# Copying an expert weight unit in DRAM with one transfer of 128 rows instead of four of 32

## What was changed

`copy_unit` issues the copy of one unit as a single transfer of 128 rows of 4096 elements, where it issued four transfers of 32 rows. Each transfer adds 16 to the semaphore `s_cv`, so the wait for all copies counts to 16 for each unit in place of 64. Which units are copied, and when, is unchanged.

```diff
             def copy_unit(d):
                 ex, j = CONV[d]
-                for q in range(4):
-                    e.dma_start(out=wb_d[d][32 * q:32 * q + 32, :], in_=wx_d[ex, j][32 * q:32 * q + 32, :]).then_inc(s_cv, 16)
+                e.dma_start(out=wb_d[d], in_=wx_d[ex, j]).then_inc(s_cv, 16)
...
-            e.wait_ge(s_cv, 64 * len(CONV))
+            e.wait_ge(s_cv, 16 * len(CONV))
```

## The program it belongs to

```python
def hierarchical_moe(h, w_rg, b_rg, w_re, b_re, w_g, w_u, w_d):
    ...
    def expert_block(args):
        xi, e = args
        return (jax.nn.silu(xi @ w_g[e]) * (xi @ w_u[e])) @ w_d[e]

    yb = lax.map(expert_block, (xb, blk_e)).reshape(P, D)
    ...

def reference(x, norm1_g, w_in, ...):
    for l in range(DEPTH):
        h = rms_norm(x, norm1_g[l])
        z = h @ w_in[l]
        ...
        x = x + (g_sgu * y_sgu + g_fox * y_fox) @ w_out[l]
        h2 = rms_norm(x, norm2_g[l])
        x = x + hierarchical_moe(h2, ...)
    return x
```

## Where the time went without the edit

| | |
|---|---|
| time, median of 3 runs | 2074.18 us (2072.07 to 2268.32) |
| the profiled execution: time, span | 2074.34 us, 2072.8 us |
| spans of the 8 cores | 2061.9 to 2072.8 us |
| PE busy | 1880.7 us (91% of the span) |
| DVE / ACT / POOL busy | 877.4 / 441.2 / 285.4 us |
| chain that ended last | PE 57%, DMA 38%, issue 3% |
| DMA queue q0 (GpSimd's) | 50576 packets, 319.98 MB, 93.0% |

### Profiler output for the unedited kernel

The page is one execution under the profiler, slowest core; times in us unless marked ns, Lnnn a source line. Parts: engine busy times, 40 slices in busy tenths (PEclk is TensorE's granted clock), DMA queues, the critical chain, the costliest instruction groups (busy, mean ns, idle before and its releaser), DMA issues.

```text
span 2072.8 us, 32791 instructions; the slowest of 8 cores (2061.9 to 2072.8 us)
## 1 busy us (share of the span) xinstructions
PE 1880.7 (91%) x12892; PEld 1026.0 (50%) x12892; DVE 877.4 (42%) x1345; ACT 441.2 (21%) x693; POOL 285.4 (14%) x564
## 2 busy tenths in 40 slices
PE   6999999889999999999979978889889889888886
PEld 3444444664444444444666555455455455455452
DVE  5721211220533023031555655556555555556555
ACT  6642026872120110100321011011011011011010
POOL 0122122211231111111101100111111101111110
PEclk9999999999999999999999999999999999999998
DMA  9999999999989999899999999999999999999996
GB/s 259 213 118 126 121 129 124 123 111 127 123 131 138 138 137 138 132 225 166 134 139 180 212 203 196 210 203 197 210 203 197 209 205 198 209 203 199 208 204 220
DMA packets 57351, 358.39 MB, mean 173 GB/s; under 512 B 10417, under 2 KB 10673, under 8 KB 24497
## 3 DMA queue, kind: packets, MB, share of 16 engines
q0 software_dynamic: 50576, 319.98, 93.0%
q1 hardware_dynamic: 6626, 36.31, 5.4%
HBM read 603.84 MB, written 72.35 MB: 326 GB/s over the span
## 4 chain that ended last, share of the span: by engine, by line
PE 57%; DMA 38%; issue 3%; DVE 1%; ACT 0%; DVEq 0%; POOLq 0%; SPq 0%; ACTq 0%
DMA arena<-wx 35%; PE ps L753 11%; PE ps L783 5%; PE ps L589 5%; PE ps L768 5%; PE ps L885 5%; PE ps L571 4%; PE ps L930 3%; PE ps L692 3%; PE ps L707 3%; PE ps L627 3%; PE ps L866 2%; PE ps L662 2%; PE ps L642 2%; DMA arena<-xo 1%
## 5 line engine op out<-in xcount | busy, mean ns | idle before, releaser
L1408 DVE TENSOR_TENSOR arena<-arena,ps 128x1024 f32<-128x1024 f32 x240 | 293.0, 1221 | 214.2 <-PE ps L930 213.7
L885 PE MATMUL ps<-arena 128*128 128x512 bf16 x1024 | 281.3, 402 | 107.6 <-DMA arena<-wx 105.1
L930 PE MATMUL ps<-arena 128*128 128x512 bf16 x960 | 265.6, 402 | 0.0
L866 PE MATMUL ps<-arena 128*128 128x128 bf16 x4096 | 243.0, 221 | 6.3 <-DVE arena L1390 3.3
L866 PEld LDWEIGHTS ps<-arena 128*128 128x128 bf16 x4096 | 235.0, 99 | 6.5 <-issue 6.5
L885 PEld LDWEIGHTS ps<-arena 128*128 128x128 bf16 x1024 | 100.3, 102 | 256.0 <-issue 161.0
L753 PE MATMUL ps<-arena 128*128 128x512 bf16 x1024 | 222.0, 379 | 0.0
L410 POOL DMA_DIRECT2D arena<-wx x131 | 69.7, 535 | 746.1 <-PE ps L917 380.8
L416 POOL DMA_DIRECT2D wb<-wx x244 | 119.0, 506 | 362.5 <-PE ps L783 89.9
L930 PEld LDWEIGHTS ps<-arena 128*128 128x128 bf16 x960 | 98.8, 103 | 128.1 <-issue 26.0
L753 PEld LDWEIGHTS ps<-arena 128*128 128x128 bf16 x1024 | 100.1, 98 | 120.1
(11 more groups left out here) (196 smaller groups left out, 1859.2 us busy)
## 6 DMA issues: line engine op xcount, KB each, us to landing
arena<-wx POOLq DMA_DIRECT2D x131, 1024.0 KB, 26.0
wb<-wx POOLq DMA_DIRECT2D x244, 256.0 KB, 26.8
arena<-wb POOLq DMA_DIRECT2D x61, 1024.0 KB, 26.8
arena<-wd POOLq DMA_DIRECT2D x104, 512.0 KB, 19.3
arena<-xo SPq DMA_DIRECT2D x16, 1024.0 KB, 18.8
arena<-xp SPq DMA_DIRECT2D x8, 1024.0 KB, 14.7
out<-arena SPq DMA_DIRECT2D x8, 1024.0 KB, 7.0
arena<-g2B SPq DMA_DIRECT2D x1, 1024.0 KB, 28.5
```

Source lines behind the costliest of these rows:

```text
L866: t = e.matmul(psG[:, cc * 128:(cc + 1) * 128], mT[:, c_, j * 128:(j + 1) * 128], Sm[:, j, :], start=(j == 0), stop=(j == 7))
L885: t = e.matmul(ps[:, bank, :], XeT[ex % 2][:, c_, :], w3[:, k, :], start=(c_ == 0), stop=(c_ == 15))
L930: t = e.matmul(ps[:, 2 * hf + nn, :], SgT[x % 8][:, j, :], Yb[x % 4][:, n * 512:(n + 1) * 512], start=(q == 0), stop=(q == 1))
L1408: e.tensor_tensor(out=x1[:, j, hf * 1024:(hf + 1) * 1024], in0=x1[:, j, hf * 1024:(hf + 1) * 1024], in1=psf(2 * hf, 2), op=ALU.add).then_i ...
```

## Forecast, written ahead of the run

The prediction took TensorE to bound the kernel while copies run and the stream of expert loads after about 1100 us. Removed issues lay off the path, so all terms summed to 0 us: 2073 us, range 2062 to 2095.

## Timing with the edit

Slower: a run takes 0.61% more time than it did.

The kernel takes 2084.96 us (median; before 2073.12 us beside it). The ratio is 1.0061, 95% interval 1.0041 to 1.0081: some 12 us slower, within 2%, but clear of the noise. I had forecast 2073 us.

What follows compares the result with a forecast made beforehand.

Steps and rivals of the forecast that it cites:

- GpSimd loses some 85 us of issuing: On GpSimd, 183 of 244 copy issues go, some 85 us; it sat idle 362.5 us ahead of them, so 0 us.
- the bytes, the queue and their order stay: In the copies' queue and the expert stream, nothing on the path is removed, so the sum is 0 us.
- The term put at nothing: Over the whole kernel, the summed effect of the change on the path: 0 us.
- TensorE bounds the dense part: While copies run, 86.9 to 1025.4 us, TensorE is the bound, waiting 1.3 us for dense weights; faster copies gain nothing.
- the expert part stays: After about 1100 us expert loads bound; all copies have landed and nothing leaves that stream: 0 us.
- The way to a slower kernel that was named: In the dense part, copies 20% slower, 127 us more, dense loads late, time about 2170 us; one chance in ten.

## Looking back

### Why the prediction was wrong

The forecast was 2073 us, no change; the kernel became 0.61% slower (0.41 to 0.81%), about 12 us. The time is within the range of 2062 to 2095 us, but a loss clear of the noise came where none was forecast, by a mechanism that the forecast did not have.

**The main cause.** One transfer of 128 rows whose two sides are contiguous is cut into 32 pieces of 32 KB written, where four of 32 rows gave 64 pieces of 16 KB. The packets that bring TensorE its instructions run on the same DMA engines and come late behind these pieces. In attention (from the end of the query/key projection to the first product of `u`), TensorE's waits with no data to wait for grew from 7.6 to 14.7 us (median of the cores, those over 0.7 us), the stage from 112.1 to 124.2 us, and every other stage stayed within 1 us. With the transfers left single but the rows of the target spread apart, so that each piece is one row of 8 KB, attention took 107.1 us and the kernel 0.9979 of the time of the kernel before. The time goes by the size of a piece, and neither by the size nor by the number of the transfers (the first and third row are of one chip, the others of a second one; ratios are to the kernel before on the same chip):

| copies | pieces of a copy, KB written each | waits over 0.7 us (sum, median of the cores), longest | attention | ratio to before |
|---|---|---|---|---|
| 1 x 128 rows (the change) | 32, 32 KB | 14.7 us, 5.6 us | 124.2 us | 1.0061 |
| 2 x 64 rows | 32, 32 KB | 14.9 us, 5.0 us | 122.8 us | 1.0056 |
| 4 x 32 rows (before) | 64, 16 KB | 7.6 us, 3.4 us | 112.1 us | 1 |
| 8 x 16 rows | 128, 8 KB | 3.9 us, 2.4 us | 106.8 us | 0.9979 |
| 1 x 128 rows, rows spread | 128, 8 KB | 3.7 us, 2.0 us | 107.1 us | 0.9979 |

The packet records of the stage say how long a piece takes: in the median 4.7 us for 32 KB, 2.3 us for 16 KB and 1.1 to 1.2 us for 8 KB. The longest waits are 5.6, 3.4 and 2.0 to 2.4 us.

Only attention suffers, for it runs through its instructions fastest while copies run: on core 0 before, 9 packets of 16 KB came on TensorE's instruction queue (q8) in its 108.8 us, and 9 in the 250 us from 600 us on. In the expert part they come more often than from 600 us on (49 in 840 us), but no copies run there, and the loads' 8 KB packets took 0.6 us (median).

That the wait is for instructions rests on three observations. The waits stand at the same places in the program on every core and in every kernel, some 107 products or a multiple of that apart. Each of the 243 waits over 0.7 us of this kind in attention, on eight cores in each of the eight kernels traced, ended 0.5 to 1.6 us after a packet of 16 KB named "instruction" had landed on q8; a core has only 9 or 10 of these packets in the stage, so a time picked at random would follow one that closely in about one case in ten. And with the ten copies that GpSimd issues during attention left out, the waits are there until the DMA engines fall idle (share 0.01) and gone from then on. What stays inferred is the standing in line itself: no record says when a packet was asked for, nor which engine carried it. The Trainium skill, "DMA: Bandwidth & Descriptors", section "Queues, rings and completion order", says that a DMA engine takes turns between its queues and drains a whole packet of one before it goes to the next. By that rule a fetch waits at least for the rest of the piece that its engine is moving; that the longest wait grows with the piece agrees.

**The clock adds to it.** The chain of core 0 after the change, around its wait of 3.97 us (start, us, what):

```profile
427.66 0.22 PE ps L641
...
428.09 3.97 issue
...
432.78 0.43 PE ps L641
```

The same product of 128 x 512 takes 0.22 us of the chain ahead of the wait and 0.43 us behind it: half speed, 1.2 in place of 2.4 GHz; the granted clock is 1.00 from 426 to 428 us and 0.50 from 432 to 434 us. The mean granted clock of the stage fell from 0.97 to 0.91 on this core, and its TensorE was busy 7.0 us longer for the same products. So of the 19.1 us that this core lost in attention, some 12 are idle and 7 are the lower clock. Core 0 lost more than most: by the mean of the eight cores attention grew by 10.4 us, 6.7 of them idle and 3.7 busy.

Point by point:

- That GpSimd loses some 85 us of issuing, none of it on the path: right. Its busy time fell by 87.6 us. With eight transfers for each copy it issues 488 times (236.6 us) and the kernel is faster, not slower.
- That the bytes, the queue and their order stay and nothing is removed from the path, so that the sum is 0 us: here the forecast failed. It counted the bytes and the issues of the copies and left out how the transfer is cut up, and who else waits at the DMA engines. The trace of before already had the signs: waits of TensorE for "issue" in attention (6.1 and 4.6 us at the two longest lines of the slowest core), packets of an instruction queue, and 64 rather than 128 data packets for a copy of 128 rows, which shows that neighbouring rows are joined. The term put at nothing was +12 us.
- That TensorE bounds the dense part, so that a change at the DMA engines gains or costs nothing while the dense weights come in time: too wide. Waits for dense weights stayed small (1.1 and 1.0 us, median of the cores), but the engine needs its instructions too.
- That the expert part stays: right, 944.7 and 944.5 us from the first to the last gather of tokens.
- The way to a slower kernel that was named, a rate of copying 20% lower that makes dense loads late and costs some 100 us, is not what happened: the DMA engines moved 124 GB/s in attention before and 123 GB/s after (core 0). It had the longer runs right as the thing that changes, and their victim wrong.

What stays open: with the ten copies of attention alone back in four transfers the kernel took 1.0018 (1.0008 to 1.0027) of the time of before; with the four ahead of them too, 1.0010 (0.9997 to 1.0022). The waits at the first two places of attention shrank from 4.8 to 3.8 us, as expected if single copies still in the queue had caused them, but the two times don't differ clearly.

### What to carry to other kernels

When background DMA keeps the engines full, look at the size of its pieces, not only at its bytes: here one transfer of 128 contiguous rows had pieces twice as long as one of 32 rows, and TensorE's instructions came late behind them. Look for it in a stage of many short instructions that shows "issue" waits at equal distances in the program; smaller pieces (fewer rows to a transfer, or a target whose rows do not join) gained 0.2% here where larger ones lost 0.6%. A difference between two kernels in the packets of a queue, less 16 for each transfer more or fewer, is the difference in pieces.

### What the runs showed of the hardware that I had not expected

- Four transfers of 32 rows and two of 64 are cut differently (64 pieces and 32); one of 128 rows again into 32. The rows of 8 KB written were joined by two and by four; with 16 rows to a transfer, or with the target's rows spread, none were (128 pieces).
- A wait for instructions of up to 5.6 us, while copies in 32 KB pieces move at some 123 GB/s. It ends 0.5 to 1.6 us after the 16 KB instruction packet has landed.
- Behind a wait of 3.97 us amid short products TensorE's granted clock was 0.50. With such waits the products cost over half as much again as the added idle time (12 us idle and 7 us slower products on core 0, 6.7 and 3.7 us by the mean of the cores).
- 488 transfers of 16 rows and 61 of 128 rows move the copies at the same rate (124 GB/s in attention in both).
- In the expert part a unit read as float32 in place of bfloat16 costs 3 us more (ten units: 934 to 964.5 us), though both land in about 26 us.
